# State products in halves of 64 rows, and a recurrence step with one sum over three terms

### What is the reference?

```
abar = exp(a * dt)                                   # complex, per group and state
bu   = einsum('gpc,blgc->blgp', bbar, u)
h[t] = abar * h[t-1] + bu[t]                         # associative_scan over the tokens
y    = einsum('gcp,blgp->blgc', c_re, h_re) - einsum('gcp,blgp->blgc', c_im, h_im) + d * u
y    = gelu(y); y = y * sigmoid(y @ w_glu + b_glu)
x    = x + gate * (concat(attention * silu(za), y * silu(zs)) @ w_out)
```

### What does the change do?

The states `Hst` move from a tile of their own to the place of `Hblk`, and `Hblk`, its copies and its zeros go. `carried` multiplies 64 rows of `Gm` by the 40 columns of `Hst` in the same 64 rows, once for each group of a pair; a bank of y now holds eight groups of one parity instead of four pairs with padding. In a recurrence step both products are written beside the term `four` in the tile `rec`, and one reduction sums the three. GpSimd's later work waits for one signal of the states instead of two, and ScalarE no longer waits for the final states before it evicts y.

```diff
-        Hst = HY[:, :].rearrange("p (r i j) -> p r i j", r=2, i=NI)
-        Hblk = R1[:, 1280:1280 + 2560].rearrange("p (r i h j) -> p r i h j", r=2, i=NI, h=2)
+        Hst = R1[:, 2 * NI * J:4 * NI * J].rearrange("p (r i j) -> p r i j", r=2, i=NI)
-        rec = sb("rec", [P, 2, 2, NI])
+        rec = R1[:, 4 * NI * J:4 * NI * J + 6 * NI * (JP // 4)].rearrange("p (x r i k) -> p x r i k", x=3, r=2, i=NI)
...
+                def y_of(i, h):
+
+                    return work.bank(l, f"y{i // 8 * 2 + h}")[:, i % 8 * J:(i % 8 + 1) * J]
+
                 def carried(n):
 
-                    pe.wait_ge(*work.room(l, f"y{n}"))
-                    for q in range(4):
-                        i = 4 * n + q
+                    if n % 2 == 0:
+                        for h in range(2):
+                            pe.wait_ge(*work.room(l, f"y{n + h}"))
+                    for i in range(4 * n, 4 * n + 4):
                         for r in range(2):
-
-                            at = 1280 + (r * NI + i) * 2 * J
-                            mm(work.bank(l, f"y{n}")[:, q * NPAIR:(q + 1) * NPAIR],
-                               Gm[:, r, i, 1:T + 1].rearrange("p t c -> p (t c)"), R1[:, at:at + NPAIR],
-                               r == 0 and q == 0, False, True)
+                            for h in range(2):
+                                states = slice(h * NST, (h + 1) * NST)
+                                mm(y_of(i, h), Gm[states, r, i, 1:T + 1].rearrange("p t c -> p (t c)"),
+                                   Hst[states, r, i, :], r == 0 and i % 8 == 0, False, True)
...
-                pe.wait_ge(H_ready, (l + 1) * 2)
+                pe.wait_ge(H_ready, l + 1)
...
-                act.wait_ge(fin_ready, l + 1)
...
-                four, cross = (scan[:, 1, q * 256:(q + 1) * 256].rearrange("p (r i k) -> p r i k", r=2, i=NI)
-                               for q in range(2))
+                four = rec[:, 2]
+                cross = scan[:, 1, 0:2 * NI * (JP // 4)].rearrange("p (r i k) -> p r i k", r=2, i=NI)
...
-                    step.add(tt(rec[:, 0], H, a32, ALU.mult))
-                    step.add(tt(rec[:, 1], Hst[:, ::-1, :, 4 * k], a32i, ALU.mult))
-                    step.wait()
-                    own(tt(rec[:, 0], rec[:, 0], four[:, :, :, k], ALU.add))
-                    own(tt(fin[:, :, 0, :] if last else Hst[:, :, :, 4 * k + 4], rec[:, 0], rec[:, 1], ALU.add))
+                    step.add(tt(rec[:, 0, :, :, k], H, a32, ALU.mult))
+                    own(tt(rec[:, 1, :, :, k], Hst[:, ::-1, :, 4 * k], a32i, ALU.mult))
+                    terms = rec[:, :, :, :, k].rearrange("p x r i -> p r i x")
+                    own(v.tensor_reduce(fin[:, :, 0, :] if last else Hst[:, :, :, 4 * k + 4], terms, AX.X, ALU.add))
...
-                own(tt(Hst[:, :, :, 1:JP:2], Hst[:, :, :, 1:JP:2], prod, ALU.add))
-                dve.wait_ge(hblk_zero, (l + 1) * 2)
-                for h in range(2):
-                    rows = slice(h * NST, (h + 1) * NST)
-                    cp(Hblk[rows, :, :, h, :], Hst[rows]).then_inc(H_ready, 1)
+                tt(Hst[:, :, :, 1:JP:2], Hst[:, :, :, 1:JP:2], prod, ALU.add).then_inc(H_ready, 1)
...
-                for n in range(4):
-                    unit = f"ss{(12 if l else 0) + n}"
-                    pool.wait_ge(used_of(1, unit), uses_at(1, unit))
-                for h in range(2):
-                    nc.gpsimd.memset(Hblk[h * NST:(h + 1) * NST, :, :, 1 - h, :], 0.0).then_inc(hblk_zero, 1)
```

More of the change, by code:

```diff
@@ L335, in build @@
         Ssb = R1[:, 0:1280].rearrange("p (r i j) -> p r i j", r=2, i=NI)
-        Hblk = R1[:, 1280:1280 + 2560].rearrange("p (r i h j) -> p r i h j", r=2, i=NI, h=2)
-        Hpad = R1[:, 1280 + 2560:1280 + 2560 + PAD]
+        Hst = R1[:, 2 * NI * J:4 * NI * J].rearrange("p (r i j) -> p r i j", r=2, i=NI)
         P0 = R1[:, 0:1024].rearrange("p (v i k) -> p v i k", v=KV, i=NQ)
@@ L485, in build @@
         dve_step, act_step, pool_step = sem("dve_step"), sem("act_step"), sem("pool_step")
-        hblk_zero = sem("hblk_zero")
         staged = sem("staged")
@@ L569, in skew @@
                 if s == SKEW_AT[l].count(None):
-                    sp.wait_ge(zeros_set, 5)
+                    sp.wait_ge(zeros_set, 4)
                     sp.wait_ge(*work.taken(l, "K0"))
@@ L1000, in _ @@
                             ins.then_inc(work.filled(l, job), 1)
+                def y_of(i, h):
+                    return work.bank(l, f"y{i // 8 * 2 + h}")[:, i % 8 * J:(i % 8 + 1) * J]
                 def carried(n):
-                    pe.wait_ge(*work.room(l, f"y{n}"))
-                    for q in range(4):
-                        i = 4 * n + q
+                    if n % 2 == 0:
+                        for h in range(2):
+                            pe.wait_ge(*work.room(l, f"y{n + h}"))
+                    for i in range(4 * n, 4 * n + 4):
                         for r in range(2):
-                            at = 1280 + (r * NI + i) * 2 * J
-                            mm(work.bank(l, f"y{n}")[:, q * NPAIR:(q + 1) * NPAIR],
-                               Gm[:, r, i, 1:T + 1].rearrange("p t c -> p (t c)"), R1[:, at:at + NPAIR],
-                               r == 0 and q == 0, False, True)
+                            for h in range(2):
+                                states = slice(h * NST, (h + 1) * NST)
+                                mm(y_of(i, h), Gm[states, r, i, 1:T + 1].rearrange("p t c -> p (t c)"),
+                                   Hst[states, r, i, :], r == 0 and i % 8 == 0, False, True)
                 def local(n):
-                    for q in range(4):
-                        i = 4 * n + q
-                        o = work.bank(l, f"y{n}")[:, q * NPAIR:q * NPAIR + 2 * J]
+                    for i in range(4 * n, 4 * n + 4):
                         for h in range(2):
@@ L1022, in local @@
                                 rows = slice(c * 32, (c + 1) * 32)
-                                ins = mm(o[rows, h * J:(h + 1) * J], Toep[:, 2 * i + h, rows], U[:, 2 * i + h, :],
-                                         False, h == 1, True)
-                    ins.then_inc(work.filled(l, f"y{n}"), 1)
-                pe.wait_ge(H_ready, (l + 1) * 2)
+                                ins = mm(y_of(i, h)[rows], Toep[:, 2 * i + h, rows], U[:, 2 * i + h, :],
+                                         False, i % 8 == 7, True)
+                            if i % 8 == 7:
+                                ins.then_inc(work.filled(l, f"y{i // 8 * 2 + h}"), 1)
+                pe.wait_ge(H_ready, l + 1)
                 carried(0)
@@ L1348, in _ @@
                         inputs_C()
-                        act.wait_ge(zeros_set, 4)
+                        act.wait_ge(zeros_set, 3)
                         act.wait_ge(bbar_ready, 2)
@@ L1431, in _ @@
                     if m == 0:
-                        act.wait_ge(zeros_set, 5)
+                        act.wait_ge(zeros_set, 4)
                         act.wait_ge(*work.taken(l, "K0"))
@@ L1464, in exponentials @@
                         fn(sm[:, g, 3, 0:KV * n], sm[:, g, 3, 0:KV * n], ACT.Exp).then_inc(p_exp, 1)
-                act.wait_ge(fin_ready, l + 1)
-                for h in range(2):
-                    for n in (2 * h, 2 * h + 1):
+                for half in range(2):
+                    for h in range(2):
+                        n = 2 * half + h
                         act.wait_ge(*work.ready(l, f"y{n}"))
-                        src = work.bank(l, f"y{n}")[:, 0:4 * NPAIR].rearrange("p (q x) -> p q x", q=4)[:, :, 0:2 * J]
-                        fn(Ysb[:, 8 * n:8 * n + 8, :].rearrange("p (q h) j -> p q (h j)", h=2), src, ACT.Copy)\
+                        fn(Ysb[:, 16 * half + h:16 * half + 16:2, :],
+                           work.bank(l, f"y{n}")[:, 0:8 * J].rearrange("p (i j) -> p i j", i=8), ACT.Copy)\
                             .then_inc(work.emptied(l, f"y{n}"), 1)
-                    for n in (2 * h, 2 * h + 1):
+                    for n in (2 * half, 2 * half + 1):
                         act.wait_ge(*work.taken(l, f"y{n}"))
                     for t in range(0, T, 2):
-                        act.dma_start(y_turned(h, t), y_half(h, t)).then_inc(y_out[h], 16)
+                        act.dma_start(y_turned(half, t), y_half(half, t)).then_inc(y_out[half], 16)
                 exponentials(0)
@@ L2043, in _ @@
                 own(tt(Hst[:, :, :, 1:JP:2], Hst[:, :, :, 1:JP:2], even, ALU.add))
-                own(tt(Hst[:, :, :, 1:JP:2], Hst[:, :, :, 1:JP:2], prod, ALU.add))
-                dve.wait_ge(hblk_zero, (l + 1) * 2)
-                for h in range(2):
-                    rows = slice(h * NST, (h + 1) * NST)
-                    cp(Hblk[rows, :, :, h, :], Hst[rows]).then_inc(H_ready, 1)
+                tt(Hst[:, :, :, 1:JP:2], Hst[:, :, :, 1:JP:2], prod, ALU.add).then_inc(H_ready, 1)
                 b8, b8i = wide_of(S_A8R, NB, [P, 2, NI, NB])
```

(15 more changed lines are left out.)

### What did one profiled run look like?

The page is one execution under the profiler, slowest core; times in us unless marked ns, Lnnn a source line. Parts: engine busy times, 40 slices in busy tenths (PEclk is TensorE's granted clock), DMA queues, the critical chain, the costliest instruction groups (busy, mean ns, idle before and its releaser), DMA issues.

```text
span 396.7 us, 8249 instructions
## 1 busy us (share of the span) xinstructions
PE 354.9 (89%) x3122; PEld 312.3 (79%) x3122; DVE 315.8 (80%) x676; ACT 197.3 (50%) x423; POOL 64.6 (16%) x58
## 2 busy tenths in 40 slices
PE   1994779999999699999999869999998999799992
PEld 1462479988879597968969759999996898689992
DVE  1648889987899957998797776889699589987862
ACT  2365255365463117787335556427543177774432
POOL 3200000020000361000699600000000000002430
PEclk9999969999999799999999859999999999899998
DMA  7999805898839956972995072391999289522303
GB/s 256 293 383 370 192 23 215 277 189 185 266 99 260 268 180 139 349 166 88 289 315 106 4 228 74 89 170 38 290 173 226 36 211 337 131 76 63 98 2 132
DMA packets 125125, 72.27 MB, mean 182 GB/s; under 512 B 63385, under 2 KB 111605, under 8 KB 124990
## 3 DMA queue, kind: packets, MB, share of 16 engines
q1 hardware_dynamic: 111118, 65.05, 61.1%
q10 hardware_dynamic: 13968, 6.69, 7.3%
HBM read 64.74 MB, written 6.59 MB: 180 GB/s over the span
## 4 chain that ended last, share of the span: by engine, by line
PE 41%; DVE 27%; DMA 10%; SPq 9%; ACT 6%; issue 5%; ACTq 1%; DVEq 0%
PE bank L691 38%; DVE w_lo L1711 5%; DMA raw<-in_w_in 5%; SPq L536 3%; DMA R<-in_w_ada 2%; DMA R<-in_x_sample 2%; PE bank L713 2%; ACT w_hi L1281 2%; SPq L539 1%; SPq L530 1%; DVE sm L2075 1%; DVE R L2088 1%; SPq L593 1%; DVE sqsum L1659 1%; DVE R L2048 1%
## 5 line engine op out<-in xcount | busy, mean ns | idle before, releaser
L691 PE MATMUL bank<-h_hi,w_hi 128*128 128x320 f32 x448 | 140.1, 325 | 14.7 <-DVE h_lo L1915 11.9
L691 PE MATMUL bank<-h_lo,w_hi 128*128 128x320 f32 x448 | 136.1, 316 | 0.0
L691 PEld LDWEIGHTS bank<-h_hi,w_hi 128*128 128x128 f32 x448 | 87.2, 195 | 21.9 <-issue 16.1
L691 PEld LDWEIGHTS bank<-h_lo,w_hi 128*128 128x128 f32 x448 | 87.3, 195 | 0.2
L691 PE MATMUL bank<-h_hi,w_lo 128*128 128x320 f32 x448 | 83.5, 316 | 0.0
L691 PEld LDWEIGHTS bank<-h_hi,w_lo 128*128 128x128 f32 x448 | 72.3, 194 | 0.0
L1711 DVE TENSOR_TENSOR w_lo<-raw,w_hi 128x1024 fp32r<-128x1024 f32 x50 | 63.5, 1269 | 10.1 <-ACT w_hi L1281 9.8
L1281 ACT ACTIVATE w_hi<-raw 128x1024 fp32r<-128x1024 f32 x50 | 52.6, 1053 | 31.8 <-DMA raw<-in_w_in 16.1
L2313 POOL TENSOR_TENSOR ga<-xT,fing 128x320 f32<-128x320 f32 x4 | 6.5, 1630 | 142.5 <-DVE xT L2194 142.5
L691 PE MATMUL bank<-R,Gm 128*128 128x96 f32 x128 | 18.4, 308 | 5.1 <-DVE R L2048 5.1
L1461 ACT ACTIVATE R<-R,sm 128x128 f32<-128x128 f32 (+2 forms) x40 | 17.6, 443 | 10.3 <-DVE sm L2078 5.4
(11 more groups left out here) (321 smaller groups left out, 626.6 us busy)
## 6 DMA issues: line engine op xcount, KB each, us to landing
R<-in_w_ada SPq DMA_DIRECT2D x34, 512.0 KB, 6.8
raw<-in_w_in SPq DMA_DIRECT2D x32, 256.0 KB, 6.5
raw<-in_w_in SPq DMA_DIRECT2D x14, 512.0 KB, 6.4
raw<-in_w_out SPq DMA_DIRECT2D x32, 128.0 KB, 3.9
raw<-in_w_out SPq DMA_DIRECT2D x16, 256.0 KB, 4.4
raw<-in_w_ada SPq DMA_DIRECT2D x4, 512.0 KB, 7.6
R<-in_w_in SPq DMA_DIRECT2D x4, 512.0 KB, 10.6
raw<-in_w_glu SPq DMA_DIRECT2D x4, 512.0 KB, 5.8
```

Of the source, the lines that this page charges most:

```text
L691: return nc.tensor.matmul(out_, lhsT, rhs, start=start, stop=stop, skip_group_check=free)
```

### What were the times without the change?

| | before |
|---|---|
| time, median of 3 runs (lowest to highest) | 395.84 us (395.59 to 395.93) |
| the profiled execution's own time | 398.48 us |
| its span in the profile | 396.7 us |
| mean granted clock of TensorE | 0.953 |
| TensorE matmul busy | 354.9 us, 89% of the span |
| VectorE busy | 315.8 us, 80% |
| ScalarE busy | 197.3 us, 50% |
| GpSimd busy | 64.6 us, 16% |
| chain that ended last | PE 41%, DVE 27%, DMA 10% |

### What did the forecast say?

VectorE's scan was taken to hold the chain where the change acts. Layer 0 at -3.1 - 2.7 + 0.7 = -5.1 us and layer 1 at -0.9 us gave 389.8 us, set to 391.0 for absorption elsewhere, range 387.8 to 394.8.

### Did it help?

The kernel now needs 2.2% more time.

The changed kernel takes 405.64 us (median of 4, 402.37 to 405.92) against 395.80 us: a ratio of 1.0216, 95% interval 1.0177 to 1.0255. It is slower. The profiled execution took 405.92 us.

What follows compares the result with a forecast made beforehand.

Steps and rivals of the forecast that it cites:

- The scan was to get 3.1 us shorter per layer: VectorE's scan in each layer: dropping two copies and one addition in seven recurrence steps saves 1.65 + 1.4, about 3.1 us.
- The 1.65 us of the two copies: VectorE, per layer: two copies into the block-diagonal operand, 0.82 us each, are removed, 1.65 us in all.
- A recurrence step was taken to save 0.2 us: VectorE's scan: one reduction replaces two additions of 0.23 us each, saving 0.2 us a step, 1.4 us per layer.
- 64 product instructions of 128x96 become 128 of 64 rows by 40 columns: TensorE's carried products, each layer: 128 at 0.065 us take 8.3 us against 7.6, adding 0.7 us.
- The rival that the prediction named: TensorE's carried products: halves do not overlap, 0.119 us each, each layer pays 7.6 us, near 403 us; slower had chance 0.12.
- With the idle cut from 3.46 to about 0.4 us the clock should hold, which gives back 2.7 us: TensorE, layer 0: with less idle, the first 32 carried products no longer take 6.50 us instead of 3.81, saving 2.7 us.
- Layer 1 was to gain its idle of 1.61 us and pay 0.7: TensorE, layer 1: the gain is limited to its idle of 1.61 us, less 0.7 us for products, net -0.9 us.

### Why was the prediction wrong?

The prediction was 391.0 us, 387.8 to 394.8; the kernel took 405.64 us. The cause is TensorE's clock. The new carried products (states times `Gm`, into the banks y0 to y3) stream 40 columns each in place of 96, and while they run the granted clock falls to 0.50, the 1.2 GHz level, where it stays until the wide scores behind them. In the profiled executions the stretch from the first carried product to the end of the later prompt scores grew from 15.7 to 19.2 us in layer 0 and from 13.8 to 18.8 us in layer 1.

Two changes of one number show it. With the new products streaming 80 columns (the same 40 twice) and nothing else changed, the kernel took 400.39 us against 405.64 (ratios to the kernel before 1.0040 to 1.0121 against 1.0177 to 1.0255), and 32 product instructions in layer 1 took 2.02 us instead of 3.64. With the old products of 128 rows cut from 96 to 40 columns, which leaves out a part of the work, the kernel before went from 395.58 us to 408.02 us. The mean granted clock of whole executions agrees: 0.925 to 0.937 with 40 columns and 0.945 to 0.963 with 80 in the new products; 0.949 to 0.969 with 96 and 0.920 to 0.921 with 40 in the old ones. Why the number of columns decides is not shown by these runs, only that it does.

Point by point:

- The scan was to get 3.1 us shorter per layer: nearly right in layer 0, where it got 2.7 us shorter. The 1.65 us of the two copies came off whole. A recurrence step was taken to save 0.2 us and saved 0.13, since its new reduction of 96 elements to 32 held the chain for 0.34 us. The prediction had set 0.23 us beside it, what the chain showed for a reduction of 144 elements to 36; that instruction itself lasts 0.30 us in the timeline, and only its last part held the chain.
- 64 product instructions of 128x96 become 128 of 64 rows by 40 columns, at 0.065 us each, which adds 0.7 us per layer: at full clock it was even less. (The 0.065 was a guess; the row behind it gave 0.07.) 64 of them took 3.77 us, 0.059 us each, 7.5 us in all against 7.6. The two halves do overlap: a weight load lasts about 0.19 us with 64 rows (the kernel with 80 columns) as with 128, and starts twice as often. The rival that the prediction named, that each small product costs 0.119 us and the kernel takes 403 us, came near the measured time by luck: the later ones do take 0.114 us, but because of the clock. The Trainium skill, in "TensorE: Matmul & The Clock Gate", section "Part 3: Packing small matmuls", says that products on different row groups run at the same time; the 0.059 us agrees.
- "With the idle cut from 3.46 to about 0.4 us the clock should hold, which gives back 2.7 us": this is the step that failed. It took idle as the only thing that lowers the clock. In layer 0 the idle fell to 1.02 us and the first 64 instructions did run at 1.00, and then the clock fell for the rest. Layer 1, which had run at 1.00 throughout and for which no loss of clock was counted, lost most. The Trainium skill, on the same page, in "Part 1: The HAM clock gate", says that the gate follows how busy the array has been and ties its low state to idle. The trace of the kernel before agrees behind its idle of 3.46 us. It differs with the 40-column products: with the one wait behind them taken away, the clock still fell, from 1.00 to 0.78 to 0.50 in slices in which matmuls were busy 2.00 us of 2.00. The measurement decides: here the clock fell without idle.
- Layer 1 was to gain its idle of 1.61 us and pay 0.7. In the profiled execution TensorE still sat idle for 1.23 us, because VectorE waited for weights within the scan, once as before (3.46 us) and then a second time (2.93 us). The traces of all six kernels with the new layout of the states have this second wait in layer 1, of 1.24 to 3.77 us, and the two with the old layout do not. What makes these weights late was not tried.
- Not foreseen: the new layout asks for the banks y2 and y3 together, and TensorE waited 2.16 us in layer 0 for the first scores to be evicted. This is not the main cause. With that eviction moved ahead, no wait was left behind the first products, the clock fell all the same, and the kernel took 402.25 us (1.0036 to 1.0208 of the kernel before).
- Not foreseen either: y0 and y1 complete together and later, so that their transfers hold ScalarE while y2 and y3 wait. In the changed kernel itself the chain does not run through them. With 80 columns and the scores evicted early, and the clock therefore at 1.00 in the carried products of both layers, the kernel took 398.35 us, and there the chain does. With the second local group moved ahead of the third carried one as well, it took 393.76 us, ratio 0.9952 (0.9908 to 0.9996).

So once the products stream 80 columns and y leaves early, 1.8 us of the forecast gain of 4.8 us were measured. One difference stays open: the profiled execution of the changed kernel was already 1.2 us late at 33 us and 1.7 us late at the scan of layer 0. TensorE had waited 3.67 us for the sample inputs at 10 us, instead of 2.49. No run isolates this; it comes on top of the clock's part.

### What carries over to other kernels?

Cutting dead columns out of a product can make a kernel slower: when the time of a product is not set by its columns (here halves with 40 and with 80 columns both took 0.059 us an instruction), the columns removed save nothing, and they may have been what kept TensorE's clock up. Look at the granted clock of the stretch, not only at idle, before narrowing products, and count the products behind it that will run at half pace as well. When results are laid out over banks in a new way, check who last held each bank, and when each becomes complete.

### What did the hardware show?

- The clock fell without idle. Products of 64 rows by 40 columns and of 128 rows by 40 columns both ran while it went from 1.00 to 0.50, with TensorE busy throughout; with 64 rows by 80 (both layers of the kernel with the scores evicted early) and 128 rows by 96 (layer 1 before) it stayed at 1.00.
- Once the clock was at 0.50, products differed in whether it came back. Behind 3.46 us of idle it was at 1.00 again after the first 32 instructions of 128x96 (6.50 us, then 2.02 us for 16); with 128x40 the later groups of 16 took 3.64 us, and with 64x80, behind 2.06 us of idle, the last 32 took 3.71 us.
- At full clock the pace of a 64-row product was the same with 40 and with 80 columns: 3.77 us for 64 instructions of 64x40, 3.80 us for 64 of 64x80. 32 of 128x96 took 3.81 us. The weight loads filled nearly the same time (3.65 us beside those 3.81).
- A reduction over three terms, 128x96 to 128x32, held the chain for 0.34 us, against 0.46 us for the two additions that it replaces.
